# One decoder layer on eight cores: Gelu as one ScalarE pass over two channel groups, the recurrence input in two PSUM banks, contiguous expert weight rows

## What was changed

- The gate branch: before, each unit of 512 positions took a Square on ACT, a multiply-add on DVE that read the bank again, a Tanh on ACT and one more multiply-add on DVE, after which PSUM bank 3 was free. Now ACT copies the bank to SBUF, which frees it, and one Gelu pass of 1024 columns serves two units; DVE has no part in it but the product with the recurrence's output. The output of Gelu is no longer doubled, and the norm's epsilon is scaled to that.
- The recurrence input: the matmul result of odd units below 14 goes to bank 4 instead of bank 2.
- Expert weights: rows of a weight matrix are contiguous (16 KB of float32 for each partition) rather than four runs of 4 KB with gaps of 128 bytes; experts 0 and 1 keep the runs with gaps, in a tensor of their own.
- The load of expert 3's gate and up matrices is issued behind the first gathers and the first overflow load.

```diff
+NRUN = 2
...
-    wall_d = dt("wall", [NE, P, 12, RUN], F32, kind="ExternalInput").ap()
+    wall_d = dt("wall", [NE, P, 12288], F32, kind="ExternalInput").ap()
+    wrun_d = dt("wrun", [NRUN, P, 12, RUN], F32, kind="ExternalInput").ap()
...
-        G = [Z(512) for _ in range(3)]
+        G4 = Z(4 * 512)
+        G = [G4[:, 512 * k:512 * (k + 1)] for k in range(4)]
...
-        wov = Z(12 * RUN, BF16)
-        wov4 = wov.rearrange("p (k j n) -> p k j n", k=3, j=4)
-        wov_g, wov_u = [wov4[:, k, :, 0:1024].rearrange("p j (c f) -> p j c f", c=2) for k in range(2)]
-        wov_d = wov4[:, 2, :, 0:1024]
+        wov = Z(12288, BF16)
+        wov_g = wov[:, 0:4096].rearrange("p (c f) -> p c f", c=8)
+        wov_u = wov[:, 4096:8192].rearrange("p (c f) -> p c f", c=8)
+        wov_d = wov[:, 8192:12288].rearrange("p (c d) -> p c d", c=4)
...
-                    free[b] = l_gg.at(v)
+                    free[b] = l_gc.at(v)
...
+        lxb = lambda u: 4 if u < 14 and u % 2 else 2
...
                     if 0 <= s < 32:
-                        lx(s, 2)
+                        lx(s, lxb(s))
...
-                def gelu_s(v, b):
+                def gelu_c(v, b):
                     act.wait_ge(*l_lg.at(v))
-                    if v >= 3:
-                        act.wait_ge(*l_y.at(v - 3))
-                    act.activation(G[v % 3], bank(b), AF.Square, scale=GELU_S).then_inc(*l_gs.do(v))
-
-                def gelu_t(v):
-                    act.wait_ge(*l_gm.at(v))
-                    act.activation(G[v % 3], G[v % 3], AF.Tanh, scale=0.5 * GELU_C).then_inc(*l_gt.do(v))
+                    if v >= 4:
+                        act.wait_ge(*l_y.at(v - 4))
+                    act.copy(G[v % 4], bank(b)).then_inc(*l_gc.do(v))
+
+                def gelu2(w):
+                    k = (2 * w) % 4
+                    act.wait_ge(*l_gc.at(2 * w + 1))
+                    act.activation(G4[:, 512 * k:512 * k + 1024], G4[:, 512 * k:512 * k + 1024], AF.Gelu_apprx_tanh).then_inc(*l_gg.do(w))
...
+                    if (s - 19) % 2 == 0 and 0 <= (s - 19) // 2 < 8:
+                        gelu2((s - 19) // 2)
...
-                        gelu_s(s - 17, 3)
+                        gelu_c(s - 17, 3)
...
-                    if 0 <= s - 17 < 16:
-                        gelu_t(s - 17)
...
-                def gelu_m(v, b):
-                    dve.wait_ge(*l_gs.at(v))
-                    dve.scalar_tensor_tensor(G[v % 3], G[v % 3], 1.0, bank(b), ALU.add, ALU.mult).then_inc(*l_gm.do(v))
-
-                def gelu_h(v, b):
-                    dve.wait_ge(*l_gt.at(v))
-                    dve.scalar_tensor_tensor(G[v % 3], G[v % 3], 1.0, bank(b), ALU.add, ALU.mult).then_inc(*l_gg.do(v))
-
                 def gelu_y(v):
-                    dve.wait_ge(*l_gg.at(v))
+                    dve.wait_ge(*l_gg.at(v // 2))
...
-                    dve.tensor_tensor(yT[(v // 4) % 2][v % 4], G[v % 3], M[v % 4], ALU.mult).then_inc(*l_y.do(v))
+                    dve.tensor_tensor(yT[(v // 4) % 2][v % 4], G[v % 4], M[v % 4], ALU.mult).then_inc(*l_y.do(v))
...
-                    dve.tensor_scalar(msl[b % 2], bank(KB)[:, 436:440], 1.0 / 512.0, 4.0 * EPS, ALU.mult, ALU.add).then_inc(*r_ms.do(b))
+                    dve.tensor_scalar(msl[b % 2], bank(KB)[:, 436:440], 1.0 / 512.0, EPS, ALU.mult, ALU.add).then_inc(*r_ms.do(b))
...
-                        gelu_m(s - 18, 3)
...
-                        gelu_h(s - 18, 3)
...
-                        conv(s, 2)
+                        conv(s, lxb(s))
...
-                        pool.dma_start(out=wbf_d[E, :, sl].rearrange("p (j n) -> p j n", j=4), in_=wall_d[E, :, 4 * k:4 * k + 4, 0:1024]).then_inc(*pcL[g].do(3 * m + k))
+                        pool.dma_start(out=wbf_d[E, :, sl], in_=wall_d[E, :, sl]).then_inc(*pcL[g].do(3 * m + k))
...
-                        pool.dma_start(out=ring[E % NWG].rearrange("p (j c) f -> p j (c f)", j=4), in_=wall_d[E, :, 4 * k:4 * k + 4, 0:1024]
-                                       ).then_inc(*ld.do(n + k))
+                        if E < NRUN:
+                            pool.dma_start(out=ring[E % NWG].rearrange("p (j c) f -> p j (c f)", j=4), in_=wrun_d[E, :, 4 * k:4 * k + 4, 0:1024]
+                                           ).then_inc(*ld.do(n + k))
+                        else:
+                            pool.dma_start(out=ring[E % NWG], in_=wall_d[E, :, k * 4096:(k + 1) * 4096].rearrange("p (c f) -> p c f", c=8)
+                                           ).then_inc(*ld.do(n + k))
...
-                    pool.dma_start(out=wds[E % NWD], in_=wall_d[E, :, 8:12, 0:1024]).then_inc(*ld.do(n))
+                    if E < NRUN:
+                        pool.dma_start(out=wds[E % NWD], in_=wrun_d[E, :, 8:12, 0:1024]).then_inc(*ld.do(n))
+                    else:
+                        pool.dma_start(out=wds[E % NWD], in_=wall_d[E, :, 8192:12288].rearrange("p (c d) -> p c d", c=4)).then_inc(*ld.do(n))
...
                 load_gu(2)
-                load_gu(3)
                 pool.memset(wov.bitcast(F32), 0.0).then_inc(*e_zero.do(4))
...
                 load_ov(0)
+                load_gu(3)
                 for s in range(NS):
```

More of the change, by code:

```diff
@@ L26 @@
 TWO_PI = 6.283185307179586
-GELU_C = 1.5957691216057308
-GELU_S = 0.044715 ** 0.5
 NB = 2 * NE + 2 * NOVF
@@ L138, in build @@
     out_d = dt("out", [T_OWN, D], F32, kind="ExternalOutput").ap()
-    wallr = wall_d.rearrange("e p j n -> (e p) (j n)")
+    wallr = wall_d.rearrange("e p n -> (e p) n")
     with ExitStack() as st:
@@ L248, in build @@
         xt = [Rt[:, zone0 + 1024 * i:zone0 + 1024 * (i + 1)] for i in range(NT)]
-        wov_off = disp_off - 6 * RUN
+        wov_off = disp_off - 6144
         g_off = zone0 + 4 * 4096 + 3 * 2048
@@ L299, in build @@
             ev("l_" + k) for k in ("ra", "gi", "ea", "a2", "uu", "sr", "bt", "scan", "st")]
-        l_gs, l_gm, l_gt, l_gg, l_y, l_ysq = [ev("l_" + k) for k in ("gs", "gm", "gt", "gg", "y", "ysq")]
+        l_gc, l_gg, l_y, l_ysq = [ev("l_" + k) for k in ("gc", "gg", "y", "ysq")]
         r_ss, r_ms, r_rs = [ev("r_" + k) for k in ("ss", "ms", "rs")]
@@ L315, in build @@
         z_pg, z_pp, z_sq2 = l_ga.later(NU), l_gx.later(NU), l_ra.later(NU)
-        z_h3d, z_add = l_gm.later(NT), l_gs.later(NT)
+        z_h3d, z_add = ev("z_h3d"), ev("z_add")
         ADD0 = 13
@@ L759, in gateup @@
                     if kind == "b":
-                        wg_, wu_ = [w_.rearrange("p (j c) f -> p j c f", j=4) for w_ in (wgs[j % NWG], wus[j % NWG])]
+                        wg_, wu_ = wgs[j % NWG], wus[j % NWG]
                     else:
@@ L775, in gateup @@
                             for c in range(8):
-                                ins = pe.matmul(bank(b)[:, q * 256:(q + 1) * 256], lhsT=w_[:, c // 2, c % 2, f * P:(f + 1) * P],
+                                ins = pe.matmul(bank(b)[:, q * 256:(q + 1) * 256], lhsT=w_[:, c, f * P:(f + 1) * P],
                                                 rhs=hTs[s % 2][:, c, :], start=(c == 0), stop=(c == 7))
@@ L1436, in vector @@
                         addA(s - 23, 1, 0)
-                    if 0 <= s - 18 < 16:
-                        gelu_m(s - 18, 3)
                     if 0 <= s - 24 < 16:
@@ L1976, in make_in_maps @@
     wall = np.ascontiguousarray(np.concatenate([rows(inp["w_expert_gate"], 8, 512), rows(inp["w_expert_up"], 8, 512),
-                                                rows(inp["w_expert_down"], 4, D)], axis=2)
-                                .reshape(NE, P, 12, 1024))
-    wall = np.ascontiguousarray(np.pad(wall, ((0, 0), (0, 0), (0, 0), (0, RUN - 1024))))
+                                                rows(inp["w_expert_down"], 4, D)], axis=2))
+    wrun = np.ascontiguousarray(np.pad(wall[0:NRUN].reshape(NRUN, P, 12, 1024), ((0, 0), (0, 0), (0, 0), (0, RUN - 1024))))
     ar = np.arange(P, dtype=np.float32)
@@ L2006, in make_in_maps @@
         (10000.0 ** (-np.arange(0, 64, 2, dtype=np.float32) / 64.0)).astype(np.float32)[None, :], (P, 32)))
-    shared = dict(w_in=w_in, w_out=w_out, w_rt=w_rt, b_rt=b_rt, wall=wall, cst=cst, w_pg=w_pg, w_pp=w_pp,
+    shared = dict(w_in=w_in, w_out=w_out, w_rt=w_rt, b_rt=b_rt, wall=wall, wrun=wrun, cst=cst, w_pg=w_pg, w_pp=w_pp,
                   gains=gains, colp=colp, wa_bd=wa_bd, wx_bd=wx_bd, sinks=sinks, mask1=mask1, ident=ident, invf=invf)
```

## The computation

```python
h = rmsnorm(x, g_mix[i])
proj = h @ w_in[i]                       # [q | k | v | lru_x | lru_gate]
...
attn = sliding_window_attention(q, k, v, sinks[i])
lx = causal_depthwise_conv(lx, conv_w[i], conv_b[i])
lru = rg_lru(lx, lru_wa[i], lru_ba[i], lru_wx[i], lru_bx[i], lru_lambda[i])
lru = lru * jax.nn.gelu(lg)              # lg: 512 channels, the tanh form of Gelu
mix = concatenate([rmsnorm(attn, g_attn_out[i]), rmsnorm(lru, g_lru_out[i])])
x = x + mix @ w_out[i]
h2 = rmsnorm(x, g_ffn[i])
x = x + hierarchical_moe(h2, ...)        # 32 SwiGLU experts of width 512, two for each token
gate = sigmoid(rmsnorm(x, g_ple[i]) @ w_ple_gate[i])
x = x + gate * (p[i] @ w_ple_proj[i])
return rmsnorm(x, g_final)
```

## The kernel as it stood

| what | value |
|---|---|
| time before, median of 3 | 1362.28 us (1361.89 to 1369.72) |
| the profiled execution | 1367.57 us, its span 1366.0 us |
| spans of the eight cores | 1345.2 to 1366.0 us |
| busy over the span | PE 1060.1 us (78%), DVE 698.5 (51%), ACT 675.0 (49%), POOL 616.8 (45%) |
| DMA queue q0 (software) | 85024 packets, 142.47 MB, 69.2% of 16 engines |
| DMA queue q1 (hardware) | 26816 packets, 113.96 MB, 26.7% of 16 engines |
| DMA packets | 111974, of them 104800 under 8 KB |
| `wbf<-wall` copies | 39 of 1024 KB, 32.7 us to landing |
| `sb_R<-wall` loads | 57 of 1024 KB, 26.3 us to landing |
| chain that ended last | PE 43%, DMA 16%, DVE 15%, issue 11%, ACT 8%, POOL 4% |

### Profiler output for the unedited kernel

The page is one execution under the profiler, slowest core; times in us unless marked ns, Lnnn a source line. Parts: engine busy times, 40 slices in busy tenths (PEclk is TensorE's granted clock), DMA queues, the critical chain, the costliest instruction groups (busy, mean ns, idle before and its releaser), DMA issues.

```text
span 1366.0 us, 25959 instructions; the slowest of 8 cores (1345.2 to 1366.0 us)
## 1 busy us (share of the span) xinstructions
PE 1060.1 (78%) x7882; PEld 696.8 (51%) x7882; DVE 698.5 (51%) x1231; ACT 675.0 (49%) x1105; POOL 616.8 (45%) x727
## 2 busy tenths in 40 slices
PE   2555567878988878653999999999997989674874
PEld 1222224444555545442777777777765767451432
DVE  1787768889889887581222222222211212114786
ACT  3766767888887774101333333333332333223674
POOL 6666674454652234223344444444443445211554
PEclk9866688899999999755999999999997999887997
DMA  8998899999988999997899999999999899967994
GB/s 174 185 148 136 143 141 134 145 148 139 135 182 124 149 150 171 206 163 131 194 227 224 229 217 237 230 229 227 223 213 203 184 232 200 251 135 278 281 286 155
DMA packets 111974, 258.09 MB, mean 189 GB/s; under 512 B 24025, under 2 KB 30937, under 8 KB 104800
## 3 DMA queue, kind: packets, MB, share of 16 engines
q0 software_dynamic: 85024, 142.47, 69.2%
q1 hardware_dynamic: 26816, 113.96, 26.7%
HBM read 435.73 MB, written 111.15 MB: 400 GB/s over the span
## 4 chain that ended last, share of the span: by engine, by line
PE 43%; DMA 16%; DVE 15%; issue 11%; ACT 8%; POOL 4%; DVEq 1%; ACTq 0%; POOLq 0%; SPq 0%
PE ps L776 18%; PE ps L793 9%; DMA yscr<-sb_R 6%; DMA sb_R<-wall,sb_R 6%; PE ps L494 4%; DVE sb_R L1183 3%; PE ps L754 2%; DVE sb_R L1279 2%; DMA sb_R<-h2scr,sb_R 1%; PE ps L839 1%; DMA sb_R<-sb_R 1%; PE ps L658 1%; POOL sb_R L1725 1%; DMA sb_R<-ident 1%; POOL sb_R L1715 1%
## 5 line engine op out<-in xcount | busy, mean ns | idle before, releaser
L776 PE MATMUL ps<-sb_R 128*128 128x256 bf16 x3008 | 352.1, 276 | 37.0 <-DMA sb_R<-wall,sb_R 35.5
L776 PEld LDWEIGHTS ps<-sb_R 128*128 128x128 bf16 x3008 | 296.1, 99 | 92.7 <-issue 38.7
L1894 POOL DMA_INDIRECT yscr<-sb_R x94 | 95.1, 1012 | 299.7 <-DVE sb_R L1642 266.2
L1634 DVE TENSOR_TENSOR sb_R<-sb_R,ps 128x512 bf16<-128x512 f32 x94 | 64.6, 688 | 294.2 <-PE ps L776 262.0
L793 PE MATMUL ps<-sb_R 128*128 128x512 bf16 x752 | 177.8, 378 | 1.2 <-DVE sb_R L1634 1.1
L1642 DVE COPY sb_R<-ps 128x512 f32<-128x512 f32 x94 | 65.1, 692 | 186.7 <-PE ps L793 114.4
L1076 ACT ACTIVATE sb_R<-ps 128x512 f32<-128x512 f32 x94 | 56.1, 599 | 182.7 <-PE ps L776 182.4
L1070 ACT COPY sb_R<-ps 128x1024 bf16<-128x1024 bf16 x94 | 90.6, 1015 | 88.6 <-PE ps L754 88.6
L1879 POOL DMA_INDIRECT sb_R<-h2scr,sb_R x94 | 97.7, 1039 | 72.8 <-DVE sb_R L1611 30.0
L1083 ACT COPY sb_R<-ps 128x512 f32<-128x512 f32 x94 | 55.7, 593 | 150.3 <-PE ps L793 99.9
L494 PE MATMUL ps<-sb_R 128*128 128x512 bf16 x256 | 93.7, 531 | 27.9 <-ACT sb_R L884 18.0
(11 more groups left out here) (251 smaller groups left out, 2039.3 us busy)
## 6 DMA issues: line engine op xcount, KB each, us to landing
sb_R<-wall POOLq DMA_DIRECT2D x57, 1024.0 KB, 26.3
wbf<-wall POOLq DMA_DIRECT2D x39, 1024.0 KB, 32.7
sb_R<-wbf SPq DMA_DIRECT2D x39, 1024.0 KB, 11.5
sb_R<-xin SPq DMA_DIRECT2D x48, 512.0 KB, 11.5
sb_R<-yscr SPq DMA_DIRECT2D x16, 1024.0 KB, 9.7
xscr<-sb_R SPq DMA_DIRECT2D x16, 512.0 KB, 11.4
sb_R<-xscr SPq DMA_DIRECT2D x16, 512.0 KB, 11.0
out<-sb_R SPq DMA_DIRECT2D x16, 512.0 KB, 6.2
```

The lines of the kernel that those rows point to most:

```text
L776: ins = pe.matmul(bank(b)[:, q * 256:(q + 1) * 256], lhsT=w_[:, c // 2, c % 2, f * P:(f + 1) * P], rhs=hTs[s % 2][:, c, :], start=(c == 0) ...
L1894: pool.indirect_dma_start(y_d, bass.IndirectOffsetOnAxis(ap=didx[:, blk:blk + 1], axis=0), Yb[k % NY], None, bounds_check=breg(2 * T_OWN - ...
```

## Forecast, written ahead of the run

The prediction took DVE and ACT to share the limit with attention running, and a chain through one shared bank to bind the early stretch. Its terms 12 + 11 + 3 = 26 us took 1362 to 1336 us, range 1312 to 1364 us.

## Measured

New time over old: 0.9876, so faster.

The changed kernel takes 1345.61 us (median of 4, 1342.46 to 1350.69) against 1362.25 us (median of 4, 1361.89 to 1369.72). The ratio is 0.9876 with a 95% interval of 0.9849 to 0.9903: 1.2% faster. The profiled execution took 1342.88 us.

What follows compares the result with a forecast made beforehand.

Steps and rivals of the forecast that it cites:

- Gelu, forecast 12 us: Stretch with attention running: 21.8 us of DVE work go, ACT gains 10.2 us of table loads and becomes tighter; 12 us gained.
- The second bank, forecast 11 us: Early stretch: input matmuls of 3.57 us run under the convolution, one in each of three and a half blocks; 11 us gained.
- The start of the experts, forecast 3 us: First gather, 19.38 us to land, comes some 6 us forward with expert 3 behind it; half lost again, 3 us gained.
- The contiguous rows, forecast 0: Expert weight loads: contiguous rows move the same bytes, so they were given no gain.
- The case for a slower kernel: Gathers and scatters held up or expert 3 late, 19.4 us; attention loses 10.2; early 11 gained: 1381 us; slower chance 0.08.

## Looking back

### Why the forecast gain of 26 us came out as 17, and what made it

**The main cause.** Two parts made the measured gain. One is Gelu in one pass on ACT: with the old Gelu and the single bank put back the kernel took 1353.12 us against 1345.61, 7.5 us, and with the single bank alone put back it took 1346.97 us at a ratio to the kernel before of 0.9867 against 0.9876, nothing. The other is the wait between the first token gather and the first expert matmuls: 26.5 us before and 10.5 us after on the median core. The place of expert 3's load alone, moved in the kernel before, brought 8.0 us (1354.91 against 1362.86). Together these come to 15.5 of the 16.6 us measured; each of the two is uncertain by some 5 us, so the closeness of the sum proves little. The contiguous rows shorten the same wait as the order does, and also the late waits for overflow weights, but they lengthen the end of mixing by 7 to 10 us; with all rows in gapped runs and the rest of the change kept the kernel took 1346.17 us at a ratio of 0.9857, the same. So Gelu and the order make the whole gain without the rows.

**Gelu, forecast 12 us: right in mechanism, probably too large.** The prediction said that 21.8 us of DVE work go, that ACT gets 10.2 us of table loads, and that ACT becomes the tighter engine. The trace shows the second and the third: between 250 and 300 us ACT is busy 45.77 us and DVE 40.78, and the new table load is there 8 times at 1.28 us. The stretch from the 15th convolution to the 9th square before the router got 8.0 us shorter. DVE's relief was smaller than counted: it was busy 12.3 us less and not 21.8, because pieces that read and write only SBUF got longer (the product of the recurrence's input 707 to 809 ns). The term was 12 and measured 6 to 9 where only Gelu or Gelu and the bank were put back. In kernels with gapped rows and expert 3's load moved, Gelu and the bank took the ratio from 0.9939 to 0.9857, 11 us, so that 12 is not ruled out. Between 300 and 350 us the kernel before also had the matmul engine busy 43.17 us, as much as DVE with 42.98 and ACT with 42.55; the prediction left it out when it named the limit, and whether it capped the gain was not tested.

**The second bank, forecast 11 us: the step that failed.** The recurrence's input matmuls and the convolution that reads them shared one PSUM bank, and the prediction had them overlap with two. I took the input matmul of 3.57 us, which stood on the chain because it waited for the bank, and counted it in full for each of three and a half blocks. With the second bank the matmul did leave the chain, but the period of that block fell only from 37.41 us with one bank to 36.30 with two: convolution and scan on DVE and the GpSimd pieces behind them, which had been a microsecond short of the chain, took its place. Over two and a half blocks the median core gained 1.0 us. DVE was already busy 57.31 of 70 us in that early stretch, ACT and GpSimd near 50. In the whole time the bank showed nothing.

**The start of the experts, forecast 3 us: too small.** With expert 3's load behind the gathers I expected the gather to land some 6 us sooner and half of it to be lost to later loads. The wait on the slowest core fell from 19.38 to 4.81 us, and the stretch from the gather's issue to the first Silu, the expert stage's first activation, got 16.0 us shorter on the median core. Little was lost behind it: from there to the 58th Silu the changed kernel takes 1.2 us more. The order alone was worth 8.0 us in the kernel before. In the changed kernel undoing it left the ratio at 0.9871 against 0.9876, for the contiguous rows already do most of that work (14.9 us from gather to Silu). The 16.0 us are not the order's and the rows' alone: with only the scratch copies back in runs the gathers came 6 us sooner and the same stretch took 16.0 us instead of 10.5, so part of it seems to be paid for by the later gathers.

**The contiguous rows, forecast 0: right only in the sum, wrong in both places.** The prediction said only that they move the same bytes. They do, in 128 packets of 8 KB for each transfer instead of 512 of 2 KB. The hardware queue on the same DMA engines then waits longer: loads of `xin` land in 18.0 us instead of 11.5, the slowest store of the experts' input in 51.8 instead of 19.8, and at the end of mixing the pipeline stands for them, 74.7 us instead of 64.5. With the copies alone back in runs, the loads landed in 11.7 us, that stretch took 65.6 us, and the kernel took 1340.44 us, 5 us less than as changed, at a ratio of 0.9817 (0.9785 to 0.9849) against 0.9876 (0.9849 to 0.9903). On the slowest core of all four kernels with contiguous copies the slowest of those stores took 50.0 to 56.6 us, in the four with copies in runs 18.5 to 20.4. The Trainium skill, DMA: Bandwidth & Descriptors, section "Queues, rings and completion order", says that a DMA engine goes round its queues and drains a whole packet of one before it turns to the next; the landing times of the hardware queue, 18.0 us beside packets of 8 KB and 11.7 us beside copies in packets of 2 KB, agree with that. No run looked at the turns themselves, nor at whether the packets that the profile counts are the ones that the engine drains whole, so that mechanism is argued, while the cause, the shape of the copies' rows, is shown. In the last expert steps the rows bring 5 to 9 us: three waits for overflow weights of 25.27, 15.75 and 28.57 us became 19.23, 13.01 and 24.81 us. Their sum is 57.1 to 64.1 us in the five kernels with contiguous loads and 67.4 to 70.4 in the three with gapped ones.

**The case for a slower kernel.** The prediction's strongest one had larger pieces hold up gathers and scatters, and an ACT-bound attention stretch lose its table loads and gain nothing. Larger pieces did hold something up, x loads and stores and not gathers, for about 10 us; the rest did not happen.

The time of 1345.61 us lies 10 us above the forecast of 1336 us and inside its range of 1312 to 1364. That the errors partly cancelled (bank 10 us too much, Gelu about 4 too much, expert start at least 5 too little) is no merit of the sum.

### What to carry to other kernels

A piece on the chain of waits is worth at most the distance to the next chain: before counting its full length, look how busy the engines beside it are in that stretch, since 3.57 us off the chain brought 1.1 us in the block that was read and 0.4 us a block on the median core. When a bulk transfer on one DMA queue is reshaped, look at the landing times of every other queue on the same engines: copies whose rows were made contiguous landed hardly sooner themselves (30.7 us instead of 32.7) and made the loads beside them land 6.5 us later. Put a latency-critical gather ahead of bulk loads that are not due yet, and choose the row shape by stage: large rows where weights are waited for, small ones where they run in the background of a pipeline. The kernel shaped so had the lowest median of all, 1340.44 us.

### What the runs showed of the hardware

- The same 1 MB copy to the scratch lands in 27.5 to 30.7 us in 128 packets of 8 KB (four kernels) and in 32.1 to 33.7 us in 512 of 2 KB (four kernels), but beside the former a 512 KB load on the hardware queue takes 18.0 us instead of 11.5. On the slowest cores of all eight kernels the `xin` loads landed in 17.6 to 18.2 us with contiguous copies and 11.5 to 12.1 us with copies in runs.
- A table load between two passes costs 1.28 us, with 0.02 us of idle time before it and 0.01 behind; Gelu over 1024 columns takes 1.06 us and the square root over as many 1.15 us.
- The product of the recurrence's input, 128x512 float32 from SBUF to SBUF on DVE, took between 0.68 and 1.37 us for the same work. Its mean was 707 or 708 ns in the three kernels with the old Gelu and 809 or 810 ns in the five with the new one. Why some of them take twice as long was not tried.
- What the software queue still has ahead of the gathers delays the start of the experts: with four weight transfers issued ahead of them the first gather was waited for 19.38 us, with the same four in contiguous rows 7.58 us, with only two of them 4.81 us.
